# Expert layers of a two-block model: rows fetched by token, or all experts in blocks of 128

### Which function is being tuned?

```python
def peer_ffn(xn, w_q, sub_keys, expert_u, expert_v):      # 512 tokens, D = 1024, 16384 experts
    q = (xn @ w_q).reshape(B, S, PEER_HEADS, 2, PEER_QDIM // 2)
    s = jnp.einsum('bshpd,hpkd->bshpk', q, sub_keys)
    v_half, i_half = lax.top_k(s, PEER_TOPK)              # two halves of 128 keys, top 16 of each
    cand = v_half[..., 0, :, None] + v_half[..., 1, None, :]
    top_s, top_c = lax.top_k(cand.reshape(B, S, PEER_HEADS, PEER_TOPK * PEER_TOPK), PEER_TOPK)
    i1 = jnp.take_along_axis(i_half[..., 0, :], top_c // PEER_TOPK, axis=-1)
    i2 = jnp.take_along_axis(i_half[..., 1, :], top_c % PEER_TOPK, axis=-1)
    experts = i1 * PEER_NKEYS + i2                        # PEER_NKEYS = 128
    g = jax.nn.softmax(top_s.astype(jnp.float32), axis=-1)
    ...
    def chunk(args):                                      # xc: 128 tokens, ec and gc: 128 x 128
        xc, ec, gc = args
        u = expert_u[ec]
        act = jax.nn.gelu(jnp.einsum('cd,ced->ce', xc, u).astype(jnp.float32))
        return jnp.einsum('ce,ced->cd', gc * act, expert_v[ec])
```

### What was edited?

The expert layer is computed for all 16,384 experts in 128 blocks of 128, for two tiles (256 tokens) at a time: 8 products of a u block with the tokens (256 columns), gelu, a product with the gates, and 4 products with the v block (512 columns) that sum in PSUM over the 128 blocks. The u table is laid out in transposed blocks on the host; a block of u or of v is one load of 512 KB. Gates are spread into a table of 128 x 128 keys per token by a product of two one-hot matrices (`gen`, 32 groups of four tokens per tile), written to DRAM in 8 parts of 1 MB per tile and read back 1 MB per 8 blocks for a pair. `gen` of tiles 0 to 2 of a layer is put between the parts of the next tile (`gen_beside`); the last tile's heads and `gen` are put between blocks (`last_tops`, from block 4 and block 70 of a layer). Slots are now blocks, 256 in a layer, and begin after the route of the layer's fourth tile; the next layer begins after the last of them.

The core of the diff:

```diff
...
-NSLOT = 1024
-LAG = 136
-END = NSLOT + LAG + 8
-
-L1_PARTS = (("norm", 4), ("win", 24), ("qk", 6), ("mid", 46), ("branch", 22), ("route", 12), ("top", 14))
-L2_PARTS = (("norm", 5), ("win", 23), ("conv", 5), ("cmp", 10), ("att", 24), ("wout", 7), ("route", 8), ("top", 46))
+NSLOT = 512
+END = NSLOT + 6
...
+            x = 256 * (n // 4)
+            if n % 4 == 3 and part == "top":
+                return x + 4 + 64 * f
...
-            def dot(s):
-                n, k = divmod(s, 128)
-                b = n % 2
-                f = fetch_at["u", s]
-                r = f % RING
-                V.stage("dot")
-                V.wait_ge("fetch", f)
-                if k == 0 and n >= 2:
-                    V.wait_ge("wT_t", n - 2)
-                V(v.tensor_tensor_reduce(ring[:, r, :], ring[:, r, :], xn[:, b, :], 1.0, 0.0, ALU.mult, ALU.add,
-                                         aw[:, b, k:k + 1]), ("dot", s))
...
+            def weigh(c):
+
+                V.stage("weigh")
+                V.wait_ge("gelu", c)
+                V.wait_ge("gw", c // 8)
+                if c >= 3:
+                    V.wait_ge("vm", c - 3)
+                k = c % 8
+                V(v.tensor_tensor(Wt[:, c % 3, :].rearrange("p (a b) -> p a b", b=16),
+                                  AT[:, c % 2, :].rearrange("p (a b) -> p a b", b=16),
+                                  Gw[:, c // 8 % 2, :, 16 * k:16 * k + 16], ALU.mult), ("w", c))
...
+                V.wait_ge("vm", 128 * p + 127)
+                for n in (2 * p, 2 * p + 1):
+                    h = two(hres[:, n % 4, :])
+                    if n < 4:
+                        V(v.tensor_tensor(h, acc(n), h, ALU.add), ("fin", n))
+                        continue
...
+            def gen(n, j):
+
+                o1 = gen_bufs(n)[0]
+                if j == 0:
+                    gate_tables(n)
+                V.stage("gen")
+                for g in range(4 * j, 4 * j + 4):
+                    if g >= 2:
+                        V.wait_ge("g_mm", n, g - 2)
+                    for q in range(4):
+                        t_ = 4 * g + q
+                        V(v.tensor_scalar(o1[:, g % 2, q, :], iot[:, :], T3[:, 0, t_:t_ + 1], T3[:, 2, t_:t_ + 1],
+                                          ALU.is_equal, ALU.mult), *([("oh1", n, g)] if q == 3 else []))
...
+            def last_tops(n):
+                for h in range(8 if n % 4 == 3 else 2):
+                    pace(n, "top", h / 8)
+                    top(n, h, (n, "top", h / 8 + 0.0625))
+                if n % 4 == 3:
+                    gates(n, 7)
+                    for j in range(8):
+                        pace(n, "gen", j / 8)
+                        gen(n, j)
+
+            def gen_beside(n, j0, j1):
+
+                if n % 4:
+                    for j in range(j0, j1):
+                        gen(n - 1, j)
...
+                S.wait_ge("um", c)
+                if c >= 2:
+                    S.wait_ge("w", c - 2)
+                S(act(AT[:, c % 2, :], PS[c % 2][:, 0:256], ACT.Gelu if c < 256 else ACT.Gelu_apprx_tanh), ("gelu", c))
...
+                def one_hot(g):
+                    if g >= 2:
+                        S.wait_ge("g_mm", n, g - 2)
+                    for q in range(4):
+                        t_ = 4 * g + q
+                        S(act(o2[:, g % 2, q, :], iot[:, :], ACT.Square, bias=T3[:, 1, t_:t_ + 1], scale=-1.0))
+                    S.wait_own()
+                    S(act(o2[:, g % 2], o2[:, g % 2], ACT.Relu, bias=iot[:, 1:2], scale=-2.0), ("oh2", n, g))
+
+                def out_of_psum(g):
+                    if g % 4 == 0 and (n or j >= 2):
+                        S.wait_ge("g_out", *((n, j - 2) if j >= 2 else (n - 1, j + 6)))
+                    S.wait_ge("g_mm", n, g)
+                    S(act(out_[:, :, 4 * (g % 4):4 * (g % 4) + 4],
+                          PS[B + g % 2].rearrange("p (t i) -> p i t", i=128), ACT.Copy), ("g_ev", n, g))
+
+                S.stage("gen")
+                S.wait_ge("iot")
+                S.wait_ge("T3", n)
+                for g in range(4 * j, 4 * j + 4):
+                    one_hot(g)
+                    if g % 4:
+                        out_of_psum(g - 1)
+                out_of_psum(4 * j + 3)
+                S.wait_own()
+                Q(a.dma_start(Gd[n, j], out_.rearrange("p a b -> p (a b)")), "g_out%d" % (j % 2), ("g_out", n, j))
...
-                for j in range(4):
-                    r = t.matmul(acc[32 * j:32 * j + 32, tg, :], Z[:, c // 16 % 2, at:at + 32],
-                                 ring[:, f % RING, 256 * j:256 * j + 256], start=(m == 0), stop=(m == 31),
-                                 tile_position=(0, 32 * j))
-                T(r, ("vmm", t_))
...
+            def activate(c):
+
+                p, k = divmod(c, 128)
+                T.stage("um")
+                T.wait_ge("u", c)
+                if k == 0:
+                    for n in (2 * p, 2 * p + 1):
+                        T.wait_ge("XT", n, 0)
+                        T.wait_ge("XT", n, 1)
+                    T.wait_ge("sS", 4 * (p // 2) + 3, 3)
+                if c >= 2:
+                    T.wait_ge("gelu", c - 2)
+                for d in range(8):
+                    r = t.matmul(PS[c % 2][:, 0:256], ring[:, 2 * c % RING, 128 * d:128 * d + 128],
+                                 XT4[:, d, 2 * (p % 2):2 * (p % 2) + 2, :].rearrange("p a b -> p (a b)"),
+                                 start=(d == 0), stop=(d == 7))
+                T(r, ("um", c))
+
+            def add_rows(c):
+
+                p, k = divmod(c, 128)
+                T.stage("vm")
+                T.wait_ge("w", c)
+                T.wait_ge("v", c)
+                if k == 0:
+                    if p:
+                        T.wait_ge("fin", 2 * p - 1)
+                    if p % 2 == 0:
+                        T.wait_ge("g_ev", 2 * p + 2, 31)
+                for i in range(2):
+                    for h in range(2):
+                        r = t.matmul(PS[4 + 2 * i + h], Wt[:, c % 3, 128 * i:128 * i + 128],
+                                     ring[:, (2 * c + 1) % RING, 512 * h:512 * h + 512],
+                                     start=(k == 0), stop=(k == 127))
+                T(r, ("vm", c))
...
+                    T.wait_ge("oh1", n, g)
+                    T.wait_ge("oh2", n, g)
+                    if g >= 2:
+                        T.wait_ge("g_ev", n, g - 2)
+                    for q in range(4):
+                        r = t.matmul(PS[B + g % 2][:, 128 * q:128 * q + 128], o2[:, g % 2, q, :], o1[:, g % 2, q, :],
+                                     start=True, stop=True)
+                    T(r, ("g_mm", n, g))
...
+                gen_beside(n, 0, 2)
                 project(n, "glu", lambda k: yT[:, k, :], "branch", 0.1, 0.25, ("yG", n))
+                gen_beside(n, 2, 3)
                 project(n, "attb", xk, "branch", 0.25, 0.45, ("avT", n, 0), ("avT", n, 1), ("qa", n), ("qb", n))
...
-            for f, (kind, s) in enumerate(fetches):
-                n, k = divmod(s, 128)
-                tab = A[("peer_u" if kind == "u" else "peer_v") + ("" if n < 4 else "_2")][0]
-                if kind == "u":
-                    G.wait_ge("idx", n, k // 16)
-                else:
-                    G.wait_ge("idxT", n)
-                if f >= RING:
-                    old, os_ = fetches[f - RING]
-                    G.wait_ge("dot" if old == "u" else "vmm", os_)
-                ix = (idx if kind == "u" else idxT)[:, n % 2, k:k + 1]
-                Q(p.indirect_dma_start(out=ring[:, f % RING, :], out_offset=None, in_=tab,
-                                       in_offset=bass.IndirectOffsetOnAxis(ap=ix, axis=0)),
-                  "ring%d" % (f % RING), ("fetch", f))
+
+            def block(c):
+
+                pr, k = divmod(c, 128)
+                l = c // 256
+                sfx = "" if l == 0 else "_2"
+                if k == 0 and pr % 2 == 0:
+                    G.wait_ge("h", 4 * l + 3, 1)
+                    G.wait_ge("g_out", 4 * l + 2, 6)
+                    G.wait_ge("g_out", 4 * l + 2, 7)
+                    G.wait_ge("gate", 4 * l + 2, 7)
+                if c >= 4:
+                    G.wait_ge("um", c - 4)
+                Q(p.dma_start(ring[:, 2 * c % RING, :], A["k_u" + sfx][k]), "ring%d" % (2 * c % RING), ("u", c))
+                if k % 8 == 0:
+                    if c >= 16:
+                        G.wait_ge("w", c - 9)
+                    if k == 0:
+                        for n in (2 * pr, 2 * pr + 1):
+                            G.wait_ge("g_out", n, 6)
+                            G.wait_ge("g_out", n, 7)
+                    for i in range(2):
+                        src = Gd[2 * pr + i].rearrange("g p x -> p g x")[:, :, 16 * k:16 * k + 128]
+                        Q(p.dma_start(Gw[:, c // 8 % 2, 8 * i:8 * i + 8, :], src), "gw%d" % (c // 8 % 2),
```

(206 more changed lines are left out.)

259 lines of the change are left out of this document (81 added, 178 removed).

### Where does the old version spend its time?

How to read it: one execution, slowest core, us unless ns; L and a number is a source line. 1 busy time by engine, 2 the same in 40 slices (tenths; PEclk the granted TensorE clock), 3 DMA queues, 4 the chain that set the end, 5 groups by cost and what they waited for, 6 DMA issues and landing times.

```text
span 4030.1 us, 38243 instructions
## 1 busy us (share of the span) xinstructions
PE 2419.1 (60%) x14354; PEld 1053.0 (26%) x14354; DVE 2385.9 (59%) x5743; ACT 371.8 (9%) x881; POOL 2254.2 (56%) x2054
## 2 busy tenths in 40 slices
PE   6666656567576654476367844697358853333466
PEld 2333522332123211142024311353024410000011
DVE  5459869763778456545854668455854668444300
ACT  1111101110010001001000100011000100000000
POOL 0004443765657554256765767555765657777665
PEclk8787687668685766757566665757576665555565
DMA  9368998989999998789998999979998889999998
GB/s 288 103 218 333 391 365 298 357 323 398 383 400 338 377 346 322 259 310 370 352 375 306 355 354 351 403 255 342 349 385 311 301 323 349 361 361 359 360 356 313
DMA packets 342130, 1350.07 MB, mean 335 GB/s; under 512 B 38656, under 2 KB 42976, under 8 KB 312504
## 3 DMA queue, kind: packets, MB, share of 16 engines
q0 software_dynamic: 296144, 1079.12, 72.8%
q1 hardware_dynamic: 45128, 266.38, 17.2%
q10 hardware_dynamic: 672, 2.12, 0.1%
HBM read 1339.58 MB, written 7.89 MB: 334 GB/s over the span
## 4 chain that ended last, share of the span: by engine, by line
DMA 24%; PE 24%; POOL 23%; DVE 15%; issue 10%; another core or an unknown queue 3%; ACT 1%; SPq 0%; POOLq 0%; DVEq 0%
POOL ring L1937 23%; DMA ring<-in_peer_v,idxT 14%; PE ps L1538 10%; DMA ring<-in_peer_u,idx 8%; PE ps L1444 5%; DVE ring L347 5%; PE ps L1788 3%; DMA wsl<-in_k_wu 2%; DVE big L411 2%; PE ps L1520 1%; PE ps L1842 1%; DVE rowB L411 1%; PE ps L1863 1%; DVE rowB L782 1%
## 5 line engine op out<-in xcount | busy, mean ns | idle before, releaser
L347 DVE CUSTOM_DVE_ANT_0 ring<-ring,xn 128x1024 f32<-128x1024 f32 x1024 | 1235.5, 1222 | 750.2 <-DMA ring<-in_peer_u,idx 727.0
L1937 POOL DMA_INDIRECT ring<-in_peer_u,idx x1024 | 1134.2, 1108 | 904.4 <-DVE aw L347 411.3
L1444 PE MATMUL ps<-ring,Z 128*32 128x256 f32 x8192 | 960.9, 566 | 1122.7 <-DMA ring<-in_peer_v,idxT 1067.1
L1937 POOL DMA_INDIRECT ring<-in_peer_v,idxT x1024 | 1117.4, 1091 | 802.8 <-PE ps L1444 501.6
L1538 PE MATMUL ps<-wsl,xT 128*128 128x512 f32 (+1 forms) x1536 | 781.3, 663 | 103.5 <-DMA wsl<-in_k_wu 50.7
L1444 PEld LDWEIGHTS ps<-ring,Z 128*32 128x32 f32 x8192 | 209.2, 133 | 1790.0 <-DMA ring<-in_peer_v,idxT 1580.4
L1538 PEld LDWEIGHTS ps<-wsl,xT 128*128 128x128 f32 x1536 | 319.8, 217 | 522.9 <-issue 465.0
L373 DVE TENSOR_TENSOR fin<-ps,gt 128x1024 f32<-128x1024 f32 x4 | 4.9, 1222 | 198.4 <-PE ps L1492 198.4
L1788 PE MATMUL ps<-big,pers 64*64 64x8 f32 (+1 forms) x1024 | 108.9, 251 | 5.2 <-issue 5.2
L1788 PEld LDWEIGHTS ps<-big,pers 64*64 64x64 f32 x1024 | 107.5, 222 | 12.3 <-issue 10.7
L411 DVE TENSOR_TENSOR big<-big 128x512 f32<-128x512 f32 (+2 forms) x151 | 97.4, 646 | 22.0 <-ACT big L1101 13.8
(11 more groups left out here) (238 smaller groups left out, 2060.4 us busy)
## 6 DMA issues: line engine op xcount, KB each, us to landing
wsl<-in_k_wu SPq DMA_DIRECT2D x200, 1024.0 KB
wsl<-in_k_wmod SPq DMA_DIRECT2D x24, 1024.0 KB
ring<-in_peer_u,idx POOLq DMA_INDIRECT x1024
ring<-in_peer_v,idxT POOLq DMA_INDIRECT x1024
wsl<-in_k_wu SPq DMA_DIRECT2D x8, 560.0 KB
big<-in_b_gate SPq DMA_DIRECT2D x4, 1024.0 KB
L1d<-ring POOLq DMA_DIRECT2D x1, 3072.0 KB, 37.2
big<-in_conv_w SPq DMA_DIRECT2D x4, 768.0 KB, 11.5
```

What stands on the lines that cost most here:

```text
L347: V(v.tensor_tensor_reduce(ring[:, r, :], ring[:, r, :], xn[:, b, :], 1.0, 0.0, ALU.mult, ALU.add, aw[:, b, k:k + 1]), ("dot", s))
L1444: r = t.matmul(acc[32 * j:32 * j + 32, tg, :], Z[:, c // 16 % 2, at:at + 32], ring[:, f % RING, 256 * j:256 * j + 256], start=(m == 0), st ...
L1937: Q(p.indirect_dma_start(out=ring[:, f % RING, :], out_offset=None, in_=tab, in_offset=bass.IndirectOffsetOnAxis(ap=ix, axis=0)), "ring%d" ...
```

### How long did it take before?

| what | value |
|---|---|
| profiled execution, time / span | 4031.53 us / 4030.1 us |
| busy PE, DVE, POOL, ACT | 2419.1, 2385.9, 2254.2, 371.8 us |
| mean granted TensorE clock | 0.661 of full |
| DMA, all queues | 1350.07 MB, mean 335 GB/s |
| queue of the row fetches | 1079.12 MB, 72.8% of 16 engines' span |
| dot of u rows (L347, DVE) | x1024, 1235.5 us |
| sum of v rows (L1444, PE) | x8192, 960.9 us; idle before 1122.7 us, 1067.1 of it for fetched v rows |
| projections (L1538, PE) | x1536, 781.3 us |
| chain that ended last | DMA 24%, PE 24%, POOL 23%, DVE 15%, issue 10% |

### What happened to the run time?

Run time went up by 55.2%.

The changed kernel takes 6253.73 us, median of ten runs (6244.47 to 6261.84), beside 4029.91 us (4019.81 to 4042.53) for the kernel before: a ratio of 1.5515, 95% interval 1.549 to 1.554. It is slower by about 2,224 us, where the runs of either kernel spread by less than 25. The profiled execution has a span of 6244.8 us.

What follows compares the result with a forecast made beforehand. The prediction took the old kernel as bound by fetching expert rows, the new blocks by TensorE's matmuls, with dense work bare: blocks 1,820 + dense 1,170 and 930 + stalls and ends 150 = 4,070, leaning to 4,090 us, range 3,760 to 4,380.

Steps and rivals of the forecast that it cites:

- The lean: Whole kernel: likeliest 4,090 us, slightly above the sum of 4,070; slower 0.54, faster 0.38, within half a per cent 0.08.
- the price of a block: Expert blocks on TensorE: 8 times 0.44, about 3.5 us each, so 512 blocks take about 1,820 us.
- The fetches keep up: Loads inside the blocks: each block's 1.18 MB takes about 3 us at 398 GB/s, within its 3.5 us of matmul.
- The stalls between blocks, the changeovers and the end: Fourth tile's heads and gate tables stall TensorE perhaps 60 us per layer; with ends and changeovers 150 us in all.
- The dense stages stand bare: Four tiles per layer, formerly hidden beside fetches, stand alone: about 1,170 us in layer 1, 930 in layer 2.
- A gate table: 32 groups per tile in the dense stages: about 80 us of work, of which perhaps 45 us per tile show.
- A tile of layer 1: Dense work of one first-layer tile, with six more top-k heads of about 11 us each: about 245 us.
- A tile of layer 2: Dense work of one second-layer tile, from the 400 us stretch without its row work (136 + 90 + 36 us): about 195 us.
- The prediction's lower case: Whole kernel: dense stages overlap better, 1,900 us in all, and blocks run unbroken at 3.45 us: about 3,770 us.
- a fall inside the blocks: TensorE's granted clock may fall in stalls; a reason to lean from 4,070 to 4,090 us.

### Why was the prediction wrong: each float32 product stands in the trace twice?

The forecast was 4,090 us with a range of 3,760 to 4,380, leaning to slower; the kernel took 6,254 us against 4,030 before. The lean was right, the size was not: the price of a block was about half of what it took.

**Main cause.** The dense expert blocks keep TensorE busy without a gap for 6.89 us each, 512 x 6.89 = 3,528 us. Reading the same buffers as 16-bit numbers, with every column, fetched byte and wait kept, brought the whole kernel from 6,254 to 4,267 us: 1,987 of the 2,224 us lost go with the float32 products' length. Halving the columns of the u products alone, with all weight loads kept, took a block to 5.22 us and the kernel to 5,396 us, so the columns count and not the weight loads, the fetches or the chain over gelu and gates.

**The step that failed.** The prediction read: "Thirty-two matmuls of 512 columns took 13.97 us [...], so a block takes 8 times 0.44, about 3.5 us." The 32 were records of the trace, and the projection that they belong to is 2 blocks of columns by 8 products, 16 products. A float32 product is two records, each 0.43 us for 512 columns, so a product is 0.87 us and a block 8 x 0.87 = 7.0 us (measured 6.89). This could be read before, from the records of the projections and the loads of their weights, four products to a load:

```profile
L1538 PE MATMUL ps<-wsl,xT x1536: 399/592/1222, 11.2 to 3258.8; 128*128 128x512 f32 x184, 128*128 128x280 f32 x8
L1538 PE MATMUL ps<-wsl,fin x128: 592/592/1222, 169.0 to 1387.9; 128*128 128x512 f32 x128
...
wsl<-in_k_wu SPq DMA_DIRECT2D x200, 1024.0 KB
...
wsl<-in_k_wu SPq DMA_DIRECT2D x8, 560.0 KB
```

The 208 loads make 832 products, and 1,536 + 128 records are twice that. Why a float32 product is two records, no run here shows.

The Trainium skill (Perfetto Trace Analysis, Engine Utilization) gives TensorE 307.2 G elements a second, halved for FP32_LOW_HIGH; an estimate from that page for 4,096 columns of 128 elements is 1.7 us, or 3.4 us at half. The trace agrees with the half for one record (512 x 128 elements in 0.43 us are 152 G a second), but a product is two of them, and the block took 6.89 us; whether these products are what the page calls FP32_LOW_HIGH, no run shows.

**What was right.** The fetches keep up: at 6.89 us a block the DMA share is 0.51 and TensorE stands 4.4 us in all before u products. The forecast of 3.0 us for 1.18 MB at 398 GB/s is near what the run with 16-bit products shows, where the fetches do bind: 385 GB/s, and 3.3 to 3.4 us a block with heads and gate tables between. The stalls between blocks, the changeovers and the end were put at 150 us and came to 169: 1,851 + 1,833 - 3,528 = 156, and 13 at the end.

**What was too small.** The dense stages stand bare, as the prediction said, but longer: 1,307 us for 1,170 in layer 1, 1,241 for 930 in layer 2.
- A gate table was to show 45 us of its 80 per tile. Leaving out three quarters of the tables cut the dense parts by 327 us, so six cost about 73 us each, 28 more than forecast. In the trace the groups and the projections take turns: TensorE's order puts a projection of 7 to 15 us between groups, and after one of 8.05 us TensorE waited 2.54 us more, as VectorE makes the next one-hot rows only behind its own work on the projection's result.
- A tile of layer 1 was put at 245 us. The kernel before with a sixteenth of its row work takes 273 to 275 us from one route to the next in layer 1.
- A tile of layer 2 was put at 195 us: 262 us of busy time on three engines, read from a stretch of 400 us, times 0.73, as in tile 0 three engines' 314 us had fitted into 230. The factor held; the 262 us were too few. The stretch is shorter than a tile, which in the kernel before lasts 457 us from one route to the next, and 120 and 165 us of row work were taken off it, an eighth of the whole kernel's and so a full tile's, where the stretch held 108 and 137. Here is one whole tile of the kernel before (busy of PE, PEld, DVE, ACT, POOL), then its narrow v products on PE and its dot products on VectorE alone:

```profile
2347.64:2804.95 457.31, 302.67 (x1773) 137.98 (x1773) 277.79 (x685) 41.48 (x104) 286.14 (x256) 0.63 0.92 340
...
2347.64:2804.95 457.31, 118.46 (x1024) 25.91 (x1024) 0.63 0.92 340
...
2347.64:2804.95 457.31, 154.57 (x257) 0.63 0.92 340
```

  That leaves 184 + 123 + 41 = 349 us, and 0.73 of it is 255 us. In the changed kernel three tiles of layer 2 take 1,000.5 us from route to route, so about 260 each without 73 us for a table (an estimate):

```profile
3393.96 2.06 PE L1813 MATMUL ps<-skT,xT 64*128 64x128 f32 x32 [0.83 <-ACT xT L1135]
...
4394.50 2.06 PE L1813 MATMUL ps<-skT,xT 64*128 64x128 f32 x32 [0.87 <-DVE xT L798]
```

- At the start of layer 2 TensorE stands 55.9 us for a weight load. SyncE issues these loads in its order, and between two of them it waits until a table of 2.5 MB has been written to DRAM:

```profile
3181.76 0.80 SPq L2030 DMA_DIRECT2D L2d<-pers  x1
3235.35 0.40 SPq L2030 DMA_DIRECT2D pers<-L2d  x1
3236.41 2.40 SPq L2038 DMA_DIRECT2D wsl<-in_k_wu  x4
...
3247.93 17.07 PE L1599 MATMUL ps<-wsl,xT 128*128 128x512 f32 x32 [55.93 <-DMA wsl<-in_k_wu]
```

  The kernel before has the same wait, of 61.9 us; no run took it out.

The sum, forecast and measured: blocks 1,820 and 3,528; dense 2,100 and 2,548; stalls and ends 150 and 169; 4,070 and 6,245 us. The blocks are 1,708 of the 2,175 missing, the dense stages 448, of which 168 are the six tables and some 227 the tiles of layer 2, the wait at its start among them. The prediction's lower case, 3,770 us, adds 1,900 and 512 x 3.45 = 1,766, which are 3,666; its other 104 us are not named.

**Is it the products alone?** No. With products of less than a third the length the kernel still took 4,267 us, 5% over the kernel before beside it, since dense work and expert work now add. The kernel before with a sixteenth of its row work takes 2,442 us against 4,046, its dense stages some 2,240 of them: in the kernel before most of that ran beside the fetches, and the change gave this up. But TensorE's own busy time after, 5,378 us, is above 4,030. Of it 1,753 us fall in the dense stages, at granted clocks of 0.76 and 0.66 (windows: length, busy of PE, PEld, DVE, ACT, POOL; clock, DMA share, GB/s):

```profile
0.00:1307.00 1307.00, 898.33 (x3907) 557.49 (x3907) 677.27 (x1953) 407.60 (x952) 8.56 (x16) 0.76 0.45 159
3158.00:4399.00 1241.00, 854.98 (x3535) 585.89 (x3535) 526.31 (x1748) 377.95 (x927) 6.01 (x10) 0.66 0.27 96
```

Even if these 1,753 us were halved, the sum would be some 4,500 us, an estimate from these figures. So as long as these products are float32, no order of the stages would have made the change pay. Whether overlapping the dense stages with 16-bit blocks would, wasn't tried.

### What carries over to other kernels?

Before a matmul's cost is taken from a trace, count the records against the products of the program: if there are two for each, the cadence is doubled. Replacing fetched rows by all rows trades bytes for columns; price the columns at their data type (here 0.87 us for 512 in float32) and compare TensorE's sum with the whole old time first. And a stage that used to run beside a transfer is priced at its bare length: take one whole tile, from a mark in it to the same mark in the next, and take off only the transfer's work that stands in that very stretch.

### What did the runs show of the hardware?

- With TensorE busy 200 us of 200 the granted clock was 1.00, all of it at the 2.4 GHz level; in a dense stretch with TensorE busy 150 us of 200, in pieces, it was 0.55, mostly the 1.2 GHz level; in the 16-bit blocks, with TensorE busy 70 us of 100, it was 0.90. The prediction had feared a fall inside the blocks; it stayed at 0.94 to 1.00 in the float32 ones, heads and gate tables included.
- With 16-bit operands read at a stride of 4 bytes, eight products of 256 columns started 0.92 us ahead of the next group, while the float32 ones took 3.45 us. No run read packed 16-bit operands, so what the stride costs is not shown.
- A weight load recorded at 0.19 us did not keep the records of matmuls from following each other every 0.11 us (16 in 1.79 us). The Trainium skill (Perfetto Trace Analysis, Identifying the Most-Contended Engine) would have TensorE's headroom read from its share of peak FLOP/s and from weight-load busy time, not from matmul busy time. Here weight loads were busy 132.5 us of 200 in a stretch without a gap between matmuls, so in float32 they understated how full TensorE was.
- Loads of 512 KB in rows of 4 KB with gate reads in 512-byte pieces moved 385 GB/s over 100 us, at a DMA share of 1.02; the kernel before, with its row fetches by index, reached 398 GB/s in a slice of its page.
